# RG-LRU: the squared decay as a second exponential on ScalarE instead of a product on GpSimd

### Which function is being tuned?

```python
def rglru_coeffs(xc, w_a, b_a, w_x, b_x, lam):
    ...
    r = jax.nn.sigmoid(jnp.einsum('bthd,nhde->nbthe', xh, w_a).reshape(2, bsz, t, LRU_WIDTH)
                       + b_a[:, None, None, :])
    i = jax.nn.sigmoid(jnp.einsum('bthd,nhde->nbthe', xh, w_x).reshape(2, bsz, t, LRU_WIDTH)
                       + b_x[:, None, None, :])
    log_a = -LRU_C * r.astype(jnp.float32) * jax.nn.softplus(-lam.astype(jnp.float32))[:, None, None, :]
    a = jnp.exp(log_a)
    mult = jnp.sqrt(-jnp.expm1(2.0 * log_a))
    bterm = mult * (i * xc[None]).astype(jnp.float32)
    return a, bterm
```

### Which lines change?

The square of the decay, which GpSimd made from aa, becomes a second exponential of thr on ScalarE with twice the scale and bias, written over thr. The doubled constants are made once, at the start, on VectorE. GpSimd's product is gone; in its place GpSimd waits for the second exponential, and then goes on with the loads that follow.

```diff
-    hv = keep("hv", [128, 96], F32)
+    hv = keep("hv", [128, 112], F32)
...
             e.activation(out=aa[d][:], in_=thr[d][:], func=AF.Exp, scale=hv[:, HCS + col:HCS + col + 1],
                          bias=hv[:, HCS + col:HCS + col + 1]).then_inc(a_exp, 1)
+            e.wait_ge(a_exp, 2 * (2 * h + d) + 1)
+            e.activation(out=thr[d][:], in_=thr[d][:], func=AF.Exp, scale=hv[:, CS2 + col:CS2 + col + 1],
+                         bias=hv[:, CS2 + col:CS2 + col + 1]).then_inc(a_exp, 1)
 
         def root_gate(h, d):
-            e.wait_ge(p_sq, 2 * h + d + 1)
+            e.wait_ge(a_exp, 2 * (2 * h + d) + 2)
...
+        e.tensor_scalar(out=hv[:, CS2:CS2 + 16], in0=hv[:, HCS:HCS + 16], scalar1=-8.0, scalar2=None,
+                        op0=ALU.mult)
         e.tensor_scalar(out=hv[:, HCS:HCS + 16], in0=hv[:, HCS:HCS + 16], scalar1=-4.0, scalar2=None,
                         op0=ALU.mult).then_inc(v_pre, 1)
...
-        def square(h, d):
-            e.wait_ge(a_exp, 2 * h + d + 1)
-            e.tensor_tensor(out=thr[d][:], in0=aa[d][:], in1=aa[d][:], op=ALU.mult).then_inc(p_sq, 1)
-
...
         for h in range(8):
-            square(h, 0)
+            e.wait_ge(a_exp, 4 * h + 2)
             if h > 0 and mod_here(h, 1):
                 load_mod(mods_before(h, 1))
             elif h > 0 and mod_here(h, 2):
                 load_mod(mods_before(h, 2))
-            square(h, 1)
+            e.wait_ge(a_exp, 4 * h + 4)
```

More of the change, by code:

```diff
@@ L22 @@
 GMOD1, GMOD1C, GMOD2, HGT1 = 0, 8, 16, 24
-HBA, HBX, HCS, NQ, QQ, EPSC = 32, 48, 64, 80, 81, 82
+HBA, HBX, HCS, NQ, QQ, EPSC, CS2 = 32, 48, 64, 80, 81, 82, 96
 V_C, V_CC, V_BM, V_GMIX, V_GMLP, V_CW, V_CB, V_BA, V_BX, V_LAM, V_GF = 0, 8, 16, 64, 72, 80, 112, 120, 136, 152, 168
@@ L219, in build_program @@
     pe_f, v_f, a_dg = sem("pe_f"), sem("v_f"), sem("a_dg")
-    pe_g, a_g, a_exp, p_sq, a_mult = sem("pe_g"), sem("a_g"), sem("a_exp"), sem("p_sq"), sem("a_mult")
+    pe_g, a_g, a_exp, a_mult = sem("pe_g"), sem("a_g"), sem("a_exp"), sem("a_mult")
     v_t1, v_bt, v_h, v_hs, p_yl = sem("v_t1"), sem("v_bt"), sem("v_h"), sem("v_hs"), sem("p_yl")
```

### What does the profiler show before the change?

One profiled execution on the slowest core, in us unless ns is written; L12 is line 12 of the kernel. 1 busy time (PEld: TensorE's weight loads), 2 busy tenths in 40 slices (PEclk: granted clock), 3 DMA queues, 4 the chain that ended last, 5 costly groups with the idle time before them and its releaser, 6 DMA issues.

```text
span 1272.5 us, 14071 instructions; the slowest of 8 cores (1264.0 to 1272.5 us)
## 1 busy us (share of the span) xinstructions
PE 1020.2 (80%) x4787; PEld 455.8 (36%) x4880; DVE 581.2 (46%) x674; ACT 473.3 (37%) x673; POOL 216.2 (17%) x138
## 2 busy tenths in 40 slices
PE   0145778887977878759978694799999999999995
PEld 0022343443433334314433231344444444444442
DVE  1855754637547636543546475621152134115214
ACT  1134636275686555673142312431032023103200
POOL 4620002042343331433102113000000000000000
PEclk9997888998999999869989897999999999999998
DMA  9920320133432332375344251993011001101101
GB/s 216 248 37 1 132 34 5 18 57 59 64 54 50 50 50 29 51 125 139 61 139 99 100 133 66 196 168 100 1 67 67 1 1 66 67 1 66 67 1 66
DMA packets 20918, 93.80 MB, mean 74 GB/s; under 512 B 2417, under 2 KB 5105, under 8 KB 13810
## 3 DMA queue, kind: packets, MB, share of 16 engines
q0 software_dynamic: 12960, 45.09, 21.9%
q1 hardware_dynamic: 7890, 47.81, 10.2%
HBM read 121.20 MB, written 16.78 MB: 108 GB/s over the span
## 4 chain that ended last, share of the span: by engine, by line
PE 64%; DVE 16%; issue 9%; ACT 7%; DMA 2%; POOL 1%; DVEq 0%; ACTq 0%; SPq 0%; POOLq 0%
PE bank L548 17%; PE bank L533 17%; PE bank L509 4%; PE bank L482 4%; PE bank L496 4%; PE bank L363 4%; PE bank L445 3%; DVE thi L1012 2%; DVE thi L1009 2%; PE bank L453 2%; PE bank L430 2%; DVE sq L920 2%; DMA xb<-x 1%; PE bank L375 1%; PE bank L348 1%
## 5 line engine op out<-in xcount | busy, mean ns | idle before, releaser
L533 PE MATMUL bank<-hT,w_s 128*128 128x512 bf16 x1003 | 223.1, 381 | 7.4 <-ACT hid L800 6.3
L548 PE MATMUL bank<-hid,w_s 128*128 128x512 bf16 x1004 | 220.6, 379 | 1.1
L533 PEld LDWEIGHTS bank<-hT,w_s 128*128 128x128 bf16 x1024 | 100.5, 98 | 130.2 <-issue 11.6
L548 PEld LDWEIGHTS bank<-hid,w_s 128*128 128x128 bf16 x1024 | 100.2, 98 | 120.8
L800 ACT ACTIVATE hid<-bank 128x512 bf16<-128x512 f32 x128 | 76.1, 597 | 139.4 <-PE bank L533 139.4
L1076 DVE TENSOR_TENSOR hid<-hid 128x512 bf16<-128x512 bf16 x128 | 53.1, 424 | 137.4 <-ACT hid L800 137.1
L430 PE MATMUL bank<-xc,wgt 128*128 128x512 bf16 (+1 forms) x156 | 56.0, 432 | 54.0 <-ACT thr L729 46.1
L496 PE MATMUL bank<-yt,wlru_s 128*128 128x512 bf16 x251 | 63.0, 409 | 25.8 <-DVE tm L1037 25.5
L332 PE MATMUL bank<-red,ones 128*128 128x512 f32 (+1 forms) x20 | 15.4, 873 | 82.5 <-DVE red L924 82.5
L1265 POOL TENSOR_TENSOR thr<-aa 128x2304 f32<-128x2304 f32 x16 | 64.7, 4044 | 79.6 <-ACT aa L737 79.6
L509 PE MATMUL bank<-mg,wout_s 128*128 128x512 bf16 x251 | 58.4, 390 | 17.8 <-DVE xp L1050 17.5
(11 more groups left out here) (144 smaller groups left out, 1335.2 us busy)
## 6 DMA issues: line engine op xcount, KB each, us to landing
w_s<-w POOLq DMA_DIRECT2D x16, 1024.0 KB, 22.4
xb<-x SPq DMA_DIRECT2D x4, 2048.0 KB, 20.3
wmb_s<-wmb POOLq DMA_DIRECT2D x16, 512.0 KB, 5.3
xp<-x SPq DMA_DIRECT2D x8, 1024.0 KB, 5.2
x_scr<-xp SPq DMA_DIRECT2D x8, 1024.0 KB, 11.9
wma<-wma POOLq DMA_DIRECT2D x4, 1024.0 KB, 32.2
x2a<-x_scr SPq DMA_DIRECT2D x4, 1024.0 KB, 5.0
x2b<-x_scr SPq DMA_DIRECT2D x4, 1024.0 KB, 7.1
```

What stands on the lines that cost most here:

```text
L533: ins = e.matmul(banks[W1B[i % 4]][:], lhsT=w1[:, f, k, :], rhs=hT[:, b, k, :], start=k == 0, stop=k == 7)
L548: ins = e.matmul(banks[W2B[i % 3]][:], lhsT=w2[:, j, f, :], rhs=hid[:, f, :], start=f == 0, stop=f == 31)
```

### What were the times without the change?

| | before |
|---|---|
| time, median of 3 executions | 1270.55 us (1270.2 to 1274.3) |
| profiled execution: its own time / span of its slowest core | 1274.08 us / 1272.5 us |
| spans of the 8 cores | 1264.0 to 1272.5 us |
| TensorE matmuls busy | 1020.2 us (80%) |
| VectorE busy | 581.2 us (46%) |
| ScalarE busy | 473.3 us (37%) |
| GpSimd busy | 216.2 us (17%), of it 64.7 us in the 16 squares (line 1265) |
| chain that ended last, by engine | TensorE 64%, VectorE 16%, issue 9%, ScalarE 7%, DMA 2%, GpSimd 1% |

### Did it help?

Change in run time: +2.8%.

The changed kernel is slower: 1.0276 times the time of the kernel before (95% interval 1.0253 to 1.0300), about 35 us. It took 1306.4 to 1307.2 us against 1270.2 to 1274.3 us; executions in which one half of the chip ran at a lower clock, two of them of the changed kernel (1431 and 1433 us), are left out of the ratio.

A forecast was written before the change was run, and what follows sets the result against it. In the eight head steps TensorE is held up in turn by ScalarE, VectorE and weight transfers. 18.8 + 1.4 + 0.7 + 3.4 = 24.3 us on 1270.6, plus about 1 us for the clock: 1296 us, range 1284 to 1308.

The forecast's parts named there:

- Heads 1 to 4: Direction 0's tanh wait grows 2.4 us, gate2's third-bank wait about 2.3 us; 4 x 4.7 = 18.8 us in all.
- The clock: Longer gaps on TensorE may lower its granted clock in the heads; about 1 us added.
- Heads 5 and 6: TensorE waits for wfo; without the product its load leaves after 2.4 us: 2.4 + 2.4 - 4.1, about 0.7 us each.
- Head 7: The square roots wait for GpSimd, so again a loss of 0.7 us.
- Head 0: Fourier evictions follow the exponentials on ScalarE; loss put at 3.4 us.
- The strongest way to the other side: Heads end on the products; 1.7 us come off in several heads, about 1263 us; chance of faster by over 0.3% 0.04.

### Why the direction was right and the loss larger than forecast

The main cause of the 35 us is the time of the 16 added exponentials on ScalarE, about half of it because they stand ahead of evictions that TensorE waits for, and with it a lower granted clock of TensorE after the longer waits. With the exponentials' time added and the GpSimd products kept, the kernel took 1.0284 times the time before; with neither (the root taken of the decay itself), 0.9898; with the same exponentials moved behind those evictions, 1.0145, since VectorE then waits for the roots; with TensorE's two lengthened waits in heads 1 to 6 filled by matmuls that nobody reads, 1.0194 instead of 1.0276.

The forecast was a loss of 25.4 us, 1296 us; the changed kernel took 1306.4 us, inside the range of 1284 to 1308 us, near its upper end. Point by point, against the growth of the heads in the traces (37 us over the eight, medians of 8 cores):

- Heads 1 to 4, two exponentials in front of TensorE's tanh and gate2 evictions, 18.8 us: right. Each second exponential takes 2.31 us and starts 2.40 us behind the first, and eight of them are 19.2 us. These heads grew by 23.7 us; the other 4.5 us belong to the next point. The Trainium skill ("ScalarE: Activation LUTs", What ACT_TABLE_LOAD costs) states 186 ns + 0.833 ns per column, and about 93 ns more for each per-partition scale or bias: an estimate of 2.29 us here, and the trace agrees with 2.31.
- The clock, about 1 us: the step that failed most. It was named, but not worked out from rows. In heads 1 to 6 about 6 us came without new work: 4.9 us net in the stretches of gates and 1.3 us in the rest of head 1 beyond its 2.40 us exponential (in head 4 direction 1's gates went from 5.58 to 6.84 us, at a granted clock of 0.69 instead of 1.00). Filling both waits took about 10 us off; in the traces heads 1 to 6, where the waits were filled, took 9.3 us less, and about 3.6 us of these are stretches of direction 1's gates in heads 1, 2 and 6 that were slow before the change too (6.73, 6.83 and 6.81 us, and 5.58 to 5.60 us when filled). The kernel before had the price in its rows: matmuls behind a 3.68 us wait took 5.30 us for 16, where 16 at the full clock take 3.61. The Trainium skill ("TensorE: Matmul & The Clock Gate", HAM oscillation — how this bites in real kernels) describes a kernel that waits between bursts and pays the drop in each of them; the trace agrees for head 4 (0.69 behind a wait of 5.71 us), but not behind every wait (see the last section).
- Heads 5 and 6, 0.7 us each: direction 0's 2.4 us less the 1.7 us by which the load of wfo, for which TensorE waits, leaves earlier without the product: near in number, right only in part in its mechanism. The rest of these heads became 2.0 and 2.1 us shorter, which with direction 0's 2.40 us nets 0.4 and 0.3 us. But the load left only 1.2 us earlier (5.82 instead of 7.02 us after the start of direction 1's decay exponential), and gate2, whose own wait the forecast counted in heads 1 to 4 alone, ended 2.4 us later (8.95 instead of 6.55 us). So the matmuls on wfo began 0.9 and 0.7 us earlier; the other 1.4 us are the 16 matmuls themselves, 3.9 instead of 5.3 to 5.4 us without the long wait in front of them. That the clock gave this back was not in the forecast, so the near number is partly luck. The totals are 2.3 and 0.1 us, the difference being in the stretches of gates.
- Head 7, 0.7 us because the roots no longer wait for GpSimd: wrong, it was 5.0 us. The step took the product's whole 4.1 us as gained, but the second root had waited only 0.70 us for it, since a table load (1.28 us) and the first root (2.31 us) ran beside the product. On the slowest core the roots ended 1.6 us later, counted from the decay exponential, and the last 16 matmuls of in_y behind them took 5.66 instead of 4.90 us. An operation on another engine is worth the wait that it leaves, not its length.
- Head 0, 3.4 us: it was 6.2 us, 2.40 us of it ahead of direction 1's tanh and 3.5 us in the rest, where TensorE newly waited 2.7 us (slowest core) for a Fourier eviction behind the exponentials. On three of the eight cores the rest grew by about 1.9 us only, where the wait was 1.6 us on one of them (core 1). Why the remainder is there was not tried.
- The strongest way to the other side, that the heads end on the products and that removing them pays while TensorE has other work: it did not happen. Taking the products away without any exponential gave 13 us, so they did cost something; adding the exponentials with the products kept cost 36 us, and the change as a whole 35 us, so with the exponentials in place next to nothing of the 13 us is left in the time. In heads 5 and 6 the reason is in the trace: gate2 itself ends later, so that most of the wait for wfo is gone even with the products kept. (There the changed kernel is still 3.9 us shorter than with the products kept; heads 0 and 1 are 2.5 us longer, and why was not tried.)

Direction 0's second exponential alone cost 1.0156 (about 20 us), and in that run the clock took less than had been expected; how the clock's part divides between the two directions stays open.

### What carries over to other kernels?

Before work moves to an engine with idle time, look at what stands behind it in that engine's queue: here 37 us of added work on an engine that was 37% busy cost 35 us, and still 18 us when it stood behind the evictions that TensorE waits for. Price the work that leaves by the wait that it really ends, not by its length. Where TensorE's wait grows, add the matmuls that will run at the lower clock behind it, from rows of the same trace.

### What was not expected of the hardware?

The same gap does not always lower the clock. Behind a wait of 3.31 us direction 1's gates in head 4 took 5.58 us at a granted clock of 1.00 in the kernel before, and 7.82 us at 0.59 with the added exponentials directly ahead of the roots, behind the same 3.31 us; there the wait at the start of the head was longer, 5.52 instead of 3.99 us, and whether that is the reason was not tried. In one execution of the kernel before, head 2 took 44.6 us on two cores and 47.2 to 47.3 us on the other six; in head 3 the same two took 47.2 us and the others 44.7 to 44.8 us. And keeping TensorE busy in one gap moved the half-clock stretch to the next one (16 matmuls in 5.15 instead of 3.61 us in head 4): with one gap filled the time was not clearly better (1.0263, 95% interval 1.0198 to 1.0327, against 1.0276), with both it was (1.0194).
